# Expert slot table by one-hot products in place of scatters through memory, and a new order of the tiles around the experts

### What is the reference?

```python
# first block, after the mixer
h = layer_norm(DEEPNORM_ALPHA * h + y, ln1_g[i], ln1_b[i])
e = jnp.matmul(p[i], ple_proj[i]) * jax.nn.sigmoid(jnp.matmul(h, ple_gate[i]))
m = moe_ffn(h, w_router, router_bias, exp_w_up[i], exp_w_down[i])
h = layer_norm(DEEPNORM_ALPHA * h + m + e, ln2_g[i], ln2_b[i])

# moe_ffn
aff = jax.nn.sigmoid(jnp.matmul(xt, w_router))
...
padded = (counts + MOE_BLOCK - 1) // MOE_BLOCK * MOE_BLOCK
pad_end = jnp.cumsum(padded)
pad_start = pad_end - padded
dest = pad_start[s_e] + jnp.arange(A) - start[s_e]
slot_tok = jnp.full((n_slots,), T, jnp.int32).at[dest].set(s_tok)
slot_w = jnp.zeros((n_slots,), jnp.float32).at[dest].set(s_w)
...
gate, up = jnp.split(jnp.matmul(xb, w_up[e]), 2, axis=-1)
return jnp.matmul(jax.nn.silu(gate) * up, w_down[e])
...
out = jnp.zeros((T + 1, D), h.dtype).at[slot_tok].add(ys * slot_w[:, None])
```

### Which lines change?

The table in memory, its zeroing, the eight scatters and the reading back are gone. VectorE splits each slot number into block and lane, and makes eight one-hot tiles of 128x128 (the lane, times the token number) and an indicator of the block; TensorE sums their eight products into a bank, which is copied as `IDX`. The count stands after the second half of gate tile 0 (before, after gate tile 5), and the table's products after the second half of gate tile 3. Gate tiles 6 and 7 are made behind the experts, between `ple_proj` tiles 3 and 4; the weights lie in that order in the stream. VectorE's work at that end is put in a new order: three tokens' sums after the first four `ple` tiles, the last after the fifth.

```diff
 STAGES = [("in", 19, 19), ("uq", 3, 8), ("uk", 1, 4), ("uv", 1, 4), ("att", 0, 4 * HEADS1),
-          ("branch", 36, 48), ("wout", 12, 12), ("pg", 8, 8), ("pp", 2, 8),
+          ("branch", 36, 48), ("wout", 12, 12), ("pg", 6, 6), ("ple", 4, 10),
...
-       ("route", 1), ("xtok1", 8), ("count", 1), ("mout", 8), ("ln2", 2),
+       ("route", 1), ("xtok1", 8), ("count", 1), ("slots", 1), ("mout", 8), ("ln2", 2),
...
-       ("before", 128), ("iota", NB), ("tokens", 4),
+       ("before", 128), ("lane", 128), ("iota", NB + 1), ("tokens", 4),
...
+        SPL = MISC + 97 + 3 * NB
+        DBLK, DLANE = arena[:, SPL:SPL + 8], arena[:, SPL + 8:SPL + 16]
+        BEGUN = arena[:, SPL + 16:SPL + 16 + 8 * (NB + 1)].rearrange("p (g b) -> p g b", b=NB + 1)
+        INBLK = arena[:, SPL + 16 + 8 * (NB + 1):SPL + 16 + 8 * (2 * NB + 1)].rearrange("p (g b) -> p g b", b=NB)
+        assert SPL + 16 + 8 * (2 * NB + 1) <= _o["MT"]
+        LANE = R[:, 0:2].rearrange("p c (g s) -> p (c g) s", s=P)
...
+        def pg_tile(m):
+            return T0["pg"] + m if m < 6 else T0["ple"] + m - 2
+
+        def pp_tile(m):
+            return T0["ple"] + (m if m < 4 else m + 2)
...
-            four_by_halves(T0["pg"], "ln1", stats_and_route, route_on)
-            for m in range(4, C8):
-                tile(T0["pg"] + m, Xr)
-                if m == 5:
-
-                    t = A0["count"]
-                    pe.wait_ge(routed, 1)
-                    a_read(pe, t - 4)
-                    for q in range(NT):
-                        for r in range(q + 1):
-                            pe.matmul(abank(t)[:, 16 * q:16 * q + 16], cm("before") if r == q else ones,
-                                      KIN[:, 16 * r:16 * r + 16], start=(r == 0), stop=(r == q))
-                    for r in range(NT):
-                        mm = pe.matmul(abank(t)[:, 64:80], ones, KIN[:, 16 * r:16 * r + 16],
-                                       start=(r == 0), stop=(r == NT - 1))
-                    mm.then_inc(a_full, 1)
-
+            def count():
+                t = A0["count"]
+                pe.wait_ge(routed, 1)
+                a_read(pe, t - 4)
+                for q in range(NT):
+                    for r in range(q + 1):
+                        pe.matmul(abank(t)[:, 16 * q:16 * q + 16], cm("before") if r == q else ones,
+                                  KIN[:, 16 * r:16 * r + 16], start=(r == 0), stop=(r == q))
+                for r in range(NT):
+                    mm = pe.matmul(abank(t)[:, 64:80], ones, KIN[:, 16 * r:16 * r + 16],
+                                   start=(r == 0), stop=(r == NT - 1))
+                mm.then_inc(a_full, 1)
+
+            def slot_table():
+
+                t = A0["slots"]
+                a_read(pe, t - 4)
+                pe.wait_ge(slots_split, 9)
+                for g in range(2 * NT):
+                    mm = pe.matmul(abank(t)[:, 0:NB], LANE[:, g], INBLK[:, g], start=(g == 0), stop=(g == 2 * NT - 1))
+                mm.then_inc(a_full, 1)
+
+            four_by_halves(T0["pg"], "ln1", {(0, 0): stats_and_route, (0, 3): route_on, (1, 0): count,
+                                             (1, 3): slot_table})
+            for m in range(4, 6):
+                tile(pg_tile(m), Xr)
...
-            for m in range(C8):
-                tile(T0["pp"] + m, [PLE[:, k] for k in range(2)])
+            for m in range(4):
+                tile(pp_tile(m), [PLE[:, k] for k in range(2)])
+            for m in range(6, C8):
+                tile(pg_tile(m), Xr)
+            for m in range(4, C8):
+                tile(pp_tile(m), [PLE[:, k] for k in range(2)])
...
+            def ple_gate(m):
+                t = pg_tile(m)
                 m_ready(act, t)
                 act.activation(PG[:, m], mbank(t)[:, :], ACT.Sigmoid).then_inc(m_out[t % 4], 1)
+
+            for m in range(6):
+                ple_gate(m)
...
             dve.tensor_copy(DI, DMM).then_inc(slots_known, 1)
+            step.inc(dve.tensor_scalar(DBLK, DMM, 1.0 / P, None, ALU.mult))
+            sync()
+            by_block = [P, 2 * NT, NB + 1]
+            step.inc(dve.tensor_tensor(BEGUN, DBLK.rearrange("p (g o) -> p g o", o=1).to_broadcast(by_block),
+                                       cm("iota", NB + 1).rearrange("p (o b) -> p o b", o=1).to_broadcast(by_block),
+                                       ALU.is_ge))
+            sync()
+            step.inc(dve.tensor_reduce(DLANE, BEGUN, AX.X, ALU.add))
+            dve.tensor_tensor(INBLK, BEGUN[:, :, 0:NB], BEGUN[:, :, 1:NB + 1], ALU.subtract).then_inc(slots_split, 1)
+            sync()
+            step.inc(dve.scalar_tensor_tensor(out=DLANE, in0=DLANE, scalar=-float(P), in1=DMM, op0=ALU.mult, op1=ALU.add))
+            sync()
+            for g in range(2 * NT):
+                q = g % NT
+                dve.tensor_scalar(LANE[:, g], cm("lane"), DLANE[:, g:g + 1],
+                                  cstt[:, CST0["tokens"] + q:CST0["tokens"] + q + 1], ALU.is_equal, ALU.mult)\
+                    .then_inc(slots_split, 1)
...
+            t = A0["slots"]
+            a_ready(dve, t)
+            dve.tensor_copy(IDX, abank(t)[:, 0:NB]).then_inc(table_known, 1)
+            dve.wait_ge(table_known, 1)
+            dve.engine_nop().then_inc(a_out[t % 4], 1)
...
-            for m in range(C8):
+            for m in range(4):
                 ple(m)
-                if m in (5, 6):
-                    token_outputs(m - 5)
-            for q in range(2, NT):
+            for q in range(NT - 1):
                 token_outputs(q)
+            ple(4)
+            token_outputs(NT - 1)
+            for m in range(5, C8):
+                ple(m)
...
-            pool.wait_ge(ints, 2)
-            pool.dma_start(slot_tok.rearrange("(p b) o -> p (b o)", p=P), ZI).then_inc(table_zero, 16)
-            pool.wait_ge(table_zero, 16)
-            pool.wait_ge(slots_known, 1)
-            for n in range(2 * NT):
-                pool.indirect_dma_start(slot_tok, bass.IndirectOffsetOnAxis(ap=DI[:, n:n + 1], axis=0),
-                                        TOKI[:, n % NT:n % NT + 1], None).then_inc(table_set, 16)
-            pool.wait_ge(table_set, 16 * 2 * NT)
-            pool.dma_start(IDX, slot_tok.rearrange("(b p) o -> p (b o)", p=P), allow_slow_non_contiguous=True)\
-                .then_inc(table_read, 16)
-            pool.wait_ge(table_read, 16)
+            pool.wait_ge(table_known, 1)
...
-    b += _last_again(_tiles(a["w_out"][0])) + _tiles(a["ple_gate"][0])
+    b += _last_again(_tiles(a["w_out"][0])) + _tiles(a["ple_gate"][0], 0, 6 * P)
...
-    b += _tiles(a["ple_proj"][0])
+    b += _tiles(a["ple_proj"][0], 0, 4 * P) + _tiles(a["ple_gate"][0], 6 * P) + _tiles(a["ple_proj"][0], 4 * P)
...
+    put("lane", np.broadcast_to(np.arange(P) - P, (P, P)))
+    put("iota", np.broadcast_to(np.arange(NB + 1), (P, NB + 1)))
     put("tokens", np.arange(P)[:, None] + P * np.arange(NT)[None, :])
```

More of the change, by code:

```diff
@@ L144, in one, with build @@
     return ap.rearrange("p o n -> p (o n)")
-def build(nc, w_stream, x, p, positions, par, cst, sel16, x_tok, slot_tok, y_slots, out):
+def build(nc, w_stream, x, p, positions, par, cst, sel16, x_tok, y_slots, out):
     with ExitStack() as ctx:
@@ L186, in build @@
         merged, resid = sem("merged"), sem("resid")
-        routed, xtok_sent, slots_known, experts_known, ints, table_zero, table_set, table_read = (
-            sem(n) for n in ("routed", "xtok_sent", "slots_known", "experts_known", "ints", "table_zero", "table_set",
-                             "table_read"))
+        routed, xtok_sent, slots_known, experts_known, slots_split, table_known = (
+            sem(n) for n in ("routed", "xtok_sent", "slots_known", "experts_known", "slots_split", "table_known"))
         tok_sum, y_filled = sem("tok_sum"), sem("y_filled")
@@ L242, in build @@
         DMM, DWT, KIN = arena[:, MISC:MISC + 8], arena[:, MISC + 8:MISC + 16], arena[:, MISC + 16:MISC + 80]
-        DI, TOKI, BEI, ROUNDS, IDX, ZI = (
+        DI, BEI, ROUNDS, IDX = (
             arena[:, MISC + a:MISC + b].bitcast(I32) for a, b in
-            ((80, 88), (88, 92), (92, 92 + NB), (92 + NB, 93 + NB), (93 + NB, 94 + 2 * NB),
-             (94 + 2 * NB, 95 + 3 * NB)))
+            ((80, 88), (92, 92 + NB), (92 + NB, 93 + NB), (93 + NB, 93 + 2 * NB)))
+        SPL = MISC + 97 + 3 * NB
[4 more added lines that the diff above has]
+        LANE = R[:, 0:2].rearrange("p c (g s) -> p (c g) s", s=P)
         LAST = 3
@@ L468, in _ @@
             sp.dma_start(PLE, p.rearrange("(c p) s -> p c s", p=P)).then_inc(p_loaded, 16)
-            m0 = SLAB0["pp"]
+            m0 = SLAB0["ple"]
             run(NS, m0, 0)
@@ L624, in out_tiles, with four_by_halves @@
                 last_tiles(name, rhs)
-            def four_by_halves(t0, name, first, second):
+            def four_by_halves(t0, name, between):
                 n0 = st["n"]
@@ L644, in four_by_halves @@
```

(30 more changed lines are left out.)

### What does the profiler show before the change?

How to read it: one execution, slowest core, us unless ns; L and a number is a source line. 1 busy time by engine, 2 the same in 40 slices (tenths; PEclk the granted TensorE clock), 3 DMA queues, 4 the chain that set the end, 5 groups by cost and what they waited for, 6 DMA issues and landing times.

```text
span 2780.1 us, 28408 instructions
## 1 busy us (share of the span) xinstructions
PE 2648.6 (95%) x9438; PEld 1697.1 (61%) x9438; DVE 1181.8 (43%) x2142; ACT 549.4 (20%) x1164; POOL 95.6 (3%) x126
## 2 busy tenths in 40 slices
PE   7998999995999996999998999999999889999998
PEld 3444444483444443888844888866844447888657
DVE  3046664151111116646365666631410666666413
ACT  2134001030000002212222222210221432222101
POOL 0001000001000001000021000000000110000000
PEclk9999999998999998999999999999999999999999
DMA  3223221225899972222211222223322002322233
GB/s 123 76 68 144 76 75 61 76 101 142 306 353 338 335 271 91 84 84 90 84 38 46 99 91 84 90 76 117 116 70 76 8 16 84 101 88 83 84 99 128
DMA packets 89391, 317.59 MB, mean 114 GB/s; under 512 B 9888, under 2 KB 11952, under 8 KB 89296
## 3 DMA queue, kind: packets, MB, share of 16 engines
q1 hardware_dynamic: 80096, 283.26, 30.1%
q10 hardware_dynamic: 5152, 19.92, 1.8%
q0 software_dynamic: 4064, 13.34, 1.4%
HBM read 294.38 MB, written 22.04 MB: 114 GB/s over the span
## 4 chain that ended last, share of the span: by engine, by line
PE 89%; DVE 5%; ACT 2%; issue 2%; DMA 1%; POOL 0%; DVEq 0%; ACTq 0%; SPq 0%; POOLq 0%
PE bank L544 34%; PE bank L947 27%; PE bank L814 12%; PE bank L1001 2%; PE bank L1128 2%; PE bank L639 2%; PE bank L926 2%; ACT R L1218 2%; DVE stat L1615 1%; PE bank L1010 1%; PE bank L587 1%; DVE R L1630 1%; PE bank L573 1%; PE bank L826 1%; PE bank L1059 1%
## 5 line engine op out<-in xcount | busy, mean ns | idle before, releaser
L544 PE MATMUL bank<-arena,ring 128*128 128x256 f32 (+2 forms) x1856 | 571.0, 467 | 3.6 <-DVEq L1936 1.6
L544 PEld LDWEIGHTS bank<-arena,ring 128*128 128x128 f32 x1856 | 352.4, 190 | 217.1 <-issue 185.8
L544 PE MATMUL bank<-X,ring 128*128 128x512 f32 x944 | 412.0, 594 | 6.9 <-ACT X L1163 5.8
L947 PE MATMUL bank<-SQ,arena 128*128 128x256 f32 x1488 | 341.4, 379 | 0.0
L814 PE MATMUL bank<-arena 128*128 128x512 f32 x768 | 336.7, 598 | 2.6 <-ACT arena L1361 1.9
L544 PEld LDWEIGHTS bank<-X,ring 128*128 128x128 f32 x944 | 179.7, 191 | 233.1 <-issue 232.0
L947 PEld LDWEIGHTS bank<-SQ,arena 128*128 128x128 f32 x1488 | 282.7, 190 | 38.4
L814 PEld LDWEIGHTS bank<-arena 128*128 128x128 f32 x768 | 146.0, 192 | 180.8 <-issue 180.8
L947 PE MATMUL bank<-X,ring 128*128 128x256 f32 x992 | 234.9, 379 | 0.0
L947 PEld LDWEIGHTS bank<-X,ring 128*128 128x128 f32 x992 | 188.4, 190 | 26.4 <-issue 0.9
L947 PE MATMUL bank<-SQ,ring 128*128 128x256 f32 x496 | 117.3, 379 | 0.9 <-DVE R L2180 0.9
(11 more groups left out here) (322 smaller groups left out, 2529.0 us busy)
## 6 DMA issues: line engine op xcount, KB each, us to landing
ring<-w_stream SPq DMA_DIRECT2D x336, 512.0 KB, 3.3
arena<-w_stream SPq DMA_DIRECT2D x192, 512.0 KB, 5.4
y_slots<-X ACTq DMA_DIRECT2D x1, 9216.0 KB, 26.2
y_slots<-arena ACTq DMA_DIRECT2D x16, 512.0 KB, 6.5
X<-x_t SPq DMA_DIRECT2D x2, 1024.0 KB, 8.4
x_tok<-arena ACTq DMA_DIRECT2D x1, 2048.0 KB, 7.5
out_t<-X SPq DMA_DIRECT2D x16, 128.0 KB, 2.2
part<-params SPq DMA_DIRECT2D x1, 824.0 KB, 10.7
```

The costliest lines, as they stand in the source:

```text
L544: mm = pe.matmul(mbank(t)[:, 0:width], w, r, start=(k == 0), stop=(k == len(rhs) - 1))
L947: mm = pe.matmul(out, w(k), v(k), start=start and k == 0, stop=k == 3, skip_group_check=not start)
```

### How fast was the old version?

| what | before |
|---|---|
| median of three runs | 2786.91 us |
| profiled execution: its time, its span | 2781.97 us, 2780.1 us |
| busy: PE, DVE, ACT, POOL | 2648.6 us (95%), 1181.8 (43%), 549.4 (20%), 95.6 (3%) |
| PE waits for the gather of tokens (L826) | 28.1 us, once |
| PE waits for the sums of tokens (L887) | 7.9 us in 4 waits |
| second half of gate tiles 0 to 3 on PE | from 619.17 us, 13.98 us in 64 matmuls |
| VectorE from count to slot numbers | 649.95 to 654.6 us; single small operations 0.15 to 0.6 us |
| first expert product | 16 matmuls from 694.49, 9.40 us (later ones 6.87 us) |
| 8 tiles of `ple_proj` | 13.97 us in 32 matmuls |
| stretch 650 to 691 us | granted clock 0.72, DMA busy 0.75 |
| stretch 744 to 1042 us (experts) | granted clock 1.00, DMA busy 0.89, 326 GB/s |
| expert weight loads (192 of 512 KB) | the first 44 in 101.7 us from 655.12 |

### What was expected?

TensorE was taken to bound the kernel, 95% busy. Gains of 40.2 us (earlier experts) and 2.5 us (clock), less 6.3 us behind the experts, gave 36.4 us, so 2750.5 us, with 2745 to 2757 eight times in ten.

### What happened to the run time?

Faster: a run takes 1.4% less time than it did.

The changed kernel took 2746.20 us, the median of four runs (2745.93 to 2748.58); the kernel before took 2785.66 us in the same comparison (2783.45 to 2787.48). The ratio is 0.9861, with a 95% interval of 0.9844 to 0.9878: about 39.5 us faster. The profiled execution took 2746.34 us, with a span of 2744.5 us.

The account below looks back on a forecast made before the run.

Parts of the forecast that it names:

- The start of the experts: After the last gate tile: with the gather hidden, the experts start near 651.6 and not at 691.80, 40.2 us earlier.
- The count did not wait for the routing: After gate tile 0's second half: routing is known at 621.54, before the count could start near 622.8; count ends near 626.
- VectorE's one-hot tiles were ready before TensorE came for the products: Before the table product: VectorE is ready at 635 to 636, when TensorE comes to that product.
- The split into blocks and lanes: On VectorE after the count: blocks, lanes and eight one-hot tiles take about 4 us more, an estimate from neighbouring operations.
- The products were put at 1 us: On TensorE, building the table from the one-hot tiles: 1 us, with the table at 638.
- The lower clock after the wait: First expert product: 16 matmuls took 9.4 us after the idle stretch instead of 6.9; the change gives back 2.5 us.
- The sum: Whole kernel: 40.2 us earlier experts plus 2.5 us clock minus 6.3 us behind the experts gives 36.4 us gained.
- The tiles that come back: Behind the experts: two gate tiles return, 13.7 us, partly inside waits for token sums; the stretch grows 6.3 us to 41.5.
- the last gate multiplications: Behind the experts: they end about 2.3 us after the products, which take 27.5 us.
- VectorE's adds: Behind the experts, before the norm's first product: they follow the gate multiplications; 11.7 us in the kernel before.
- The way in which it would have turned slower: In the experts: starved for weights by a ring not yet full, losing over 40 us, about 2795 us; slower had chance 0.02.

### Why the prediction came out right, and which of its terms were off

**The main cause.** TensorE waited 28.06 us for the first gathered tokens, at the end of a chain that began with the count of tokens for each expert and went through memory (scatters, reading the table back, gather). In the changed kernel that wait is gone. The three parts of the change act on it from two sides. The early count starts the chain 24 us sooner (VectorE takes it up 6.7 us after the second half of the first gate tile begins, and not 30.8), the one-hot table shortens it from 32.7 to 7.9 us up to the issue of the gather, and once nothing of it is exposed, two of TensorE's own tiles in front of the experts can go behind them. With the early count alone the kernel took 2761.40 us and the wait was 5.04 us; with the table on chip alone 2765.48 us and 8.57 us; with both but all gate tiles in front 2756.23 us and no wait; with all three 2746.20 us and no wait. The kernel before took 2786.26 us beside the first three of these and 2785.66 us beside the last. With the scatters put back into the changed kernel it took 2765.18 us, with a wait of 17.50 us.

**The start of the experts.** The prediction had them 40.2 us earlier. Taken from the second half of the first gate tile, the transposes of the first block came 39.05 us earlier (72.63 us to 33.58). The count did not wait for the routing, and VectorE's one-hot tiles were ready before TensorE came for the products, both as said. The split into blocks and lanes was put at about 4 us and took 3.4. The products were put at 1 us and took 1.7 (16 instructions, two for each of the eight products), and 0.94 us instead of 0.7 stood between the last gate tile and the transposes: these two make most of the difference of 1.1 us.

**The lower clock after the wait.** The sum had 2.5 us for it, in the first expert product alone, and 2.3 us came back there (9.40 to 7.11 us). The transposes ahead of that product ran at the lower clock too (2.69 us up to the product before, 2.16 after), so the first block gave back 2.8 us in all. The granted clock says the same: 0.69 in the stretch with the wait (655 to 691 us), where TensorE was busy for 8.7 of 36 us, 0.50 from 675 to 692, and 1.00 from 633 to 700 in the changed kernel. This price did not grow with the wait: the first expert product took 8.88 us behind a wait of 5.04 us, 9.66 us behind 8.57 and behind 17.50, and 9.40 us behind 28.06.

The sum left out another 1.7 us, which came back at the last product of the experts: 8.83 us before, at a granted clock of 0.83 (1042 to 1052 us), and 7.13 after, at 1.00. The wait for the gather is not its cause. These are its rows in the kernel before, with the early count alone (a wait of 5.04 us), and with the scatters put back into the changed kernel (a wait of 17.50 us):

```profile
1042.65 8.83 PE L814 MATMUL bank<-arena 128*128 128x512 f32 x16 [1.89 <-ACT arena L1361]
...
1024.93 8.82 PE L815 MATMUL bank<-arena 128*128 128x512 f32 x16 [1.89 <-ACT arena L1362]
...
1022.25 7.13 PE L817 MATMUL bank<-arena 128*128 128x512 f32 x16 [1.89 <-ACT arena L1371]
```

The idle time just before it is the same in all three. The product took 8.8 us in these two profiled executions and 7.13 in those of the other four kernels. Why the clock fell there stays open, and so this part of the gain is, as far as is known, luck.

**The tiles that come back.** The prediction had 13.7 us of products returning behind the experts, of which 7.4 hide in waits, a net cost of 6.3 us; it was 5.88 (35.24 to 41.12 us). It put the end of the last gate multiplications 2.3 us behind the products and VectorE's adds at 11.7 us; they took 2.5 (1038.57 to 1041.12) and 11.1 (1041.04 to 1052.15). The tiles hide since VectorE was the busier engine of this stretch before (29.8 us, against 21.1 of TensorE), and its work did not grow (29.6 us after, against 32.0 of TensorE). Before, TensorE was through its products at 1066.5 and then waited for VectorE's token sums (L2105) between its transposes (L887):

```profile
1066.83 0.30 PE L887 MATMUL bank<-cstt,arena 128*128 128x128 f32 x1 [0.30 <-DVE arena L2105]
1070.13 0.33 PE L887 MATMUL bank<-cstt,arena 128*128 128x128 f32 x1 [3.00 <-DVE arena L2105]
1073.51 0.48 PE L887 MATMUL bank<-cstt,arena 128*128 128x128 f32 x1 [3.06 <-DVE arena L2105]
1075.58 6.21 PE L887 MATMUL bank<-cstt,arena 128*128 128x128 f32 x29 [1.59 <-DVE arena L2105]
```

Now three of the four sums are made while TensorE works on the gate tiles. The products are 13.6 us more; the waits between the transposes fell from 7.9 to 1.8 us, the transposes themselves took 4.4 us and not 7.3 (at a granted clock of 1.00 from 1038.5 to 1044.8, and 0.68 from 1066 to 1082 before), and the last wait, for VectorE's adds and squares ahead of the norm's first product, grew from 6.0 to 7.3 us. The prediction named the waits; the faster transposes it did not name.

**The sum and the time.** The sum was 36.4 us and the traces give 37.7 from the same start on (39.05 + 2.83 + 1.73 - 5.88). The predicted 2750.5 us was 4.3 us above the measured 2746.2, which lies 1.2 us inside the lower end of the range. Of the 4.3 us, 1.3 are this sum's (1.1 too much for the start of the experts, against 0.3 for the first block, 1.7 for the last product and 0.4 for the tiles that it had too low), 1.25 are the kernel before, whose median came out at 2785.66 and not 2786.91, and 1.7 lie between the medians (39.5 us apart) and the traces (37.7). So the mechanism held, and the sum is as near as it is in part because its misses went both ways.

**The way in which it would have turned slower** was a weight ring not full when the experts start. The experts' stretch shows no such wait: from the first block's transposes to the end of the experts the changed kernel is 4.6 us shorter (360.76 to 356.20), though the ring had 21 us (633.84 to 654.83) where it had 36.7 before.

### What carries over to other kernels?

Before a wait at the end of a long chain, compare two clocks: when the chain's result lands, and when the waiting engine runs out of other work. Starting the chain sooner, shortening it, and moving other work in front of the wait are three ways to the same microseconds, so their gains don't add: here 24.9 and 20.8 us alone, 30.0 together. When the wait is gone, work placed in front to cover it is a cost of its own; moved to where another wait stands, 7.8 of its 13.7 us were hidden. With the scatters through memory put back, and the chain so exposed again, the same move gave nothing (2765.18 us, against 2761.40 with the tiles in front).

A table of a thousand indices is cheap to invert with one-hot tiles: 3.4 us on VectorE, under TensorE's gate tiles, and 1.7 us on TensorE, which this kernel pays in full since TensorE bounds it there. The Trainium skill, in "GPSIMD Engine Reference", section "When to use GPSIMD", calls GpSimd the only option for scatters with data-dependent indexing; this table was made without a scatter, summed on chip, and the measurement decides for that, while the gather of the token rows stayed with GpSimd.

### What did the runs show of the hardware that was not expected?

The gather of 128 rows of 4 KB took 4.4 us (666.72 to 671.14) when DMA moved 166 GB/s, with the scatters put back into the changed kernel, and 8.05 us (670.17 to 678.22) when it moved 412 GB/s with a DMA share of 1.03, with the table on chip alone; with the early count alone it took 7.4 us (667.24 to 674.61) at 352 GB/s. The windows of the kernel with the table on chip alone and of the one with the scatters put back, with columns PE, PEld, DVE, ACT and POOL busy, granted clock, DMA share and GB/s:

```profile
670.00:678.50 8.50, 0.28 (x2) 0.31 (x3) 0.00 (x0) 0.00 (x0) 2.12 (x2) 0.64 1.03 412
```

```profile
666.50:671.20 4.70, 0.06 (x1) 0.09 (x2) 0.00 (x0) 0.00 (x0) 1.97 (x2) 0.50 0.57 166
```

The view of DMA issues (from issue to landing) and the timeline of the weight loads put all six kernels side by side:

| kernel | first expert weight load | first gather | gather took | GB/s meanwhile |
|---|---|---|---|---|
| before | 655.12 | 687.32 | 4.3 | 166 |
| scatters put back into the changed kernel | 635.39 | 666.72 | 4.3 | 166 |
| early count and table on chip, all gate tiles in front | 645.86 | 643.19 | 5.0 | 248 |
| early count alone | 645.20 | 667.24 | 7.2 | 367 |
| table on chip alone | 659.32 | 670.17 | 7.9 | 412 |
| changed kernel | 633.84 | 640.58 | 8.0 | 407 |

A gather 31 us or more behind the first weight load, when the stream had fallen off (44 GB/s from 685 to 690 us in the kernel before), or 2.7 us ahead of it, was quick; one 7 to 22 us behind it met the stream, and its price nearly doubled. No run changed the stream alone, so this is read from the six traces and not shown by an edit. In the changed kernel the two gate tiles (13.98 us) still cover it. The Trainium skill ("DMA: Bandwidth & Descriptors", section "Latency and other measured facts") says that lighter load on memory makes the fixed cost of a transfer smaller; the traces agree in direction, though they don't part a fixed cost from the rest. By the fit in its section "Anatomy of one DMA" a gather of 512 KB would be about 3.2 us, called an estimate; the measured 4.4 and 8.05 us (up to TensorE's start on the rows) decide.

The small scatters (512 bytes of payload each) were slow to land, in the view of DMA issues of the kernel before, with the median time to landing last:

```profile
slot_tok<-arena POOLq DMA_INDIRECT x8, 10.3
slot_tok<-arena POOLq DMA_DIRECT2D x1, 13.5 KB, 1.9
arena<-slot_tok POOLq DMA_DIRECT2D x1, 13.5 KB, 9.4
```

With the early count alone the eight scatters landed after 6.7 us in the median, and the reading back after 9.7. Of the 36.3 us of the chain in the kernel before, 10.0 went to issuing the eight scatters (one every 1.27 us) and 12.2 to the wait for the last of them; 9.7 passed from the issue of the reading back, in which each partition takes every 128th word of 13.5 KB, to the gather's issue, and 4.5 to the first tokens.
